# Memory tiles placed between projection tiles in the delta rule's preparation

## What was changed

The list of weight tiles is laid out anew: each of the 6 projection tiles (6 slots) is followed by one memory tile (2 slots), where all 6 projection tiles came first and the 6 memory tiles formed one row. Number and size of the tiles, and the slots of the bodies, stay. The staging buffers now serve both kinds in one ring with one semaphore per buffer, since a memory unit has two stores and a projection unit one. The input for the next chunk's low-rank products is loaded ahead of the slot's other transfers, and its activation on ScalarE stands one slot later, at that slot's end.

```diff
+        env["mem_row"] = mem_row = {j: i for i, j in enumerate(j for j in range(len(dense.tiles)) if dense.tiles[j][1] == "mem")}
...
+        stores_of = lambda u: 1 if dense.units[u][0] in z_tiles else 2
+        def staged_before(i):
+            return 16 * sum(stores_of(u) for u in in_order[i % 2:i:2])
...
                 for h in SLOTS:
+                    for x in at(LORA_AT, h - 2):
+                        if feat(x) == KM - 1 and x < UNITS - 1:
+                            load_loras(chunk_of(x) + 1)
                     if h in dense.load_at:
                         dense.load(sp, dense.load_at[h])
...
-                    for x in at(LORA_AT, h - 2):
-                        if feat(x) == KM - 1 and x < UNITS - 1:
-                            load_loras(chunk_of(x) + 1)
...
                         squares_and_gate(x)
                         if feat(x) == KM - 1:
                             roots(chunk_of(x))
-                            if x < UNITS - 1:
-                                lora_inputs(chunk_of(x) + 1)
...
                     if h in dense.hi_at:
                         dense.split_hi(act, dense.hi_at[h])
+                    for x in at(LORA_AT, h - 2):
+                        if feat(x) == KM - 1 and x < UNITS - 1:
+                            lora_inputs(chunk_of(x) + 1)
...
                     if i >= 2:
-                        dve.wait_ge(S(f"z_stored{i % 2}"), 16 * (i // 2))
-                    tt(staging[i % 2][:], dense.bank(u, dense_banks), rs[:, col:col + n], ALU.mult).then_inc(dense.used, 1)
+                        dve.wait_ge(S(f"staging_stored{i % 2}"), staged_before(i))
+                    if j in z_tiles:
+                        tt(staging[i % 2][:], dense.bank(u, dense_banks), rs[:, col:col + n], ALU.mult).then_inc(dense.used, 1)
+                    else:
+                        tt(kv[i % 2], dense.bank(u, dense_banks), env["mem_rs"][:], ALU.mult).then_inc(dense.used, 1)
...
     begin = 6 * len(tiles)
-    for i, f in enumerate(range(Z_Q, Z_RW)):
-        tiles.append((io["w_in"][f], "x", three(begin + 6 * i)))
-    early, held = 6, CARRY // 2
+    early, held = Z_RW - Z_Q, CARRY // 2
     slots["prepare"] = (begin, begin + 51)
     after = begin + 51
     for i in range(2 * KD):
         if i < early:
-            part = (begin + 36 + 2 * i, begin + 37 + 2 * i)
+            tiles.append((io["w_in"][Z_Q + i], "x", three(begin + 8 * i)))
+            part = (begin + 8 * i + 6, begin + 8 * i + 7)
```

More of the change, by code:

```diff
@@ L817, in stage_prepare @@
         kv = [z[:, 0:NMEM] for z in staging]
-        mem_units = [u for u in sorted(units.values()) if dense.units[u][0] not in z_tiles]
-        env["first_mem_unit"] = first_mem = mem_units[0]
-        z_units = first_mem - min(units.values())
+        in_order = sorted(units.values())
+        stores_of = lambda u: 1 if dense.units[u][0] in z_tiles else 2
+        def staged_before(i):
+            return 16 * sum(stores_of(u) for u in in_order[i % 2:i:2])
         RING = 5
@@ L893, in _ @@
                         j, col, n = dense.units[u]
+                        slot = ring_of[u] % 2
                         sp.wait_ge(dense.used, u + 1)
-                        if u < first_mem:
-                            sp.dma_start(io["z"][z_tiles[j], :, col:col + n], staging[ring_of[u] % 2][:]).then_inc(S(f"z_stored{ring_of[u] % 2}"), 16)
-                        else:
-                            i = u - first_mem
-                            sp.dma_start(io["o_mem"][:, i], kv[i % 2]).then_inc(S(f"kv_stored{i % 2}"), 16)
-                            sp.dma_start(io["kv"][:, i], kv[i % 2]).then_inc(S(f"kv_stored{i % 2}"), 16)
-                    for x in at(LORA_AT, h - 2):
-                        if feat(x) == KM - 1 and x < UNITS - 1:
-                            load_loras(chunk_of(x) + 1)
+                        if j in z_tiles:
+                            sp.dma_start(io["z"][z_tiles[j], :, col:col + n], staging[slot][:]).then_inc(S(f"staging_stored{slot}"), 16)
+                        else:
+                            for dst in (io["o_mem"], io["kv"]):
+                                sp.dma_start(dst[:, mem_row[j]], kv[slot]).then_inc(S(f"staging_stored{slot}"), 16)
                     for x in at(BODY_AT, h - 3):
@@ L907, in _ @@
                 for s in range(2):
-                    sp.wait_ge(S(f"z_stored{s}"), 16 * (z_units // 2))
-                    sp.wait_ge(S(f"kv_stored{s}"), 32 * (len(mem_units) // 2))
+                    sp.wait_ge(S(f"staging_stored{s}"), 16 * sum(stores_of(u) for u in in_order[s::2]))
             @block.gpsimd
@@ L1092, in empty @@
                 def empty(u):
-                    _, col, n = dense.units[u]
+                    j, col, n = dense.units[u]
                     i = ring_of[u]
                     dve.wait_ge(dense.ready, u + 1)
[L1096 to L1103, removed]
-                    if i >= 2:
-                        dve.wait_ge(S(f"z_stored{i % 2}"), 16 * (i // 2))
-                    tt(staging[i % 2][:], dense.bank(u, dense_banks), rs[:, col:col + n], ALU.mult).then_inc(dense.used, 1)
+                    if i >= 2:
+                        dve.wait_ge(S(f"staging_stored{i % 2}"), staged_before(i))
+                    if j in z_tiles:
+                        tt(staging[i % 2][:], dense.bank(u, dense_banks), rs[:, col:col + n], ALU.mult).then_inc(dense.used, 1)
+                    else:
+                        tt(kv[i % 2], dense.bank(u, dense_banks), env["mem_rs"][:], ALU.mult).then_inc(dense.used, 1)
                 for h in SLOTS:
@@ L1336, in stage_windows @@
         units = {s + 1: u for s, (u, second) in dense.half_at.items() if second and START <= s < END}
-        first_unit, first_tile = min(units.values()), env["first_mem_unit"]
+        first_unit, row_of = min(units.values()), lambda u: env["mem_row"][dense.units[u][0]]
         WINDOW_AT = {c: START + 4 + 2 * c for c in range(NCH)}
@@ L1356, in _ @@
                         sp.wait_ge(dense.used, u + 1)
-                        sp.dma_start(io["o_mem"][:, u - first_tile], kv[i % 2][:]).then_inc(S(f"kv_stored{i % 2}"), 16)
-                        sp.dma_start(io["kv"][:, u - first_tile], kv[i % 2][:]).then_inc(S(f"kv_stored{i % 2}"), 16)
+                        sp.dma_start(io["o_mem"][:, row_of(u)], kv[i % 2][:]).then_inc(S(f"kv_stored{i % 2}"), 16)
+                        sp.dma_start(io["kv"][:, row_of(u)], kv[i % 2][:]).then_inc(S(f"kv_stored{i % 2}"), 16)
                     for c in at(WINDOW_AT, h):
```

## What the kernel has to compute

```python
lru_x, lru_y, swa_p, rw, gl = jnp.split(xn @ w_in[l], IN_SPLITS, axis=-1)
...
q, k, v = jnp.split(swa_p, [...], axis=-1)        # windowed attention: Z_Q, Z_K, Z_V
oC, shift, S = rwkv_mix(rw, ...)                   # the delta rule
...
def mem_kv(mem, g, w_mem_kv):
    k, v = jnp.split(rmsnorm(mem, g) @ w_mem_kv, 2, axis=-1)
...
def rwkv_mix(...):
    g = jax.nn.sigmoid(gl) @ g2
    kk = kk / jnp.maximum(jnp.sqrt(jnp.sum(kk * kk, axis=-1, keepdims=True)), 1e-12)
    kh = hs(kf * (1.0 + (a - 1.0) * k_a))
    o, S = rwkv_scan(rf, hs(decay), kh, vh, -kk, kk * hs(a), S0.astype(f32))
    bonus = jnp.sum(rf * kh * r_k, axis=-1, keepdims=True) * vh
```

## The kernel as it stood

| what | value |
| --- | --- |
| time, median of 3 runs | 2712.59 us (2709.65 to 2712.72) |
| span of the profiled execution (its own time is not listed apart from the runs) | 2708.1 us |
| TensorE busy over the span | 2526.5 us (93%) |
| VectorE, ScalarE busy | 1515.1 us (56%), 986.2 us (36%) |
| mean granted TensorE clock, share of full speed | 0.968 |
| preparation: first body's products and last body's products on VectorE | 381.2 and 520.9 us |
| dense matmuls of the projection tiles in the preparation | from 332.2 us on, to 472.4 us |
| dense matmuls of memory tiles, preparation and windows | 473.1 to 645.0 us |

### Its profile

One profiled execution on the slowest core, in us unless ns is written; L12 is line 12 of the kernel. 1 busy time (PEld: TensorE's weight loads), 2 busy tenths in 40 slices (PEclk: granted clock), 3 DMA queues, 4 the chain that ended last, 5 costly groups with the idle time before them and its releaser, 6 DMA issues. The chain is left out here.

```text
span 2708.1 us, 49430 instructions
## 1 busy us (share of the span) xinstructions
PE 2526.5 (93%) x20502; PEld 2373.8 (88%) x20502; DVE 1515.1 (56%) x2355; ACT 986.2 (36%) x1641; POOL 306.4 (11%) x587
## 2 busy tenths in 40 slices
PE   8999989677999999985999987899999999989997
PEld 6999967566999999974999986799999999989997
DVE  5656447544444445445573414488845787368863
ACT  5243157243233323314133202255533554345542
POOL 0111113200000000000002100021111111123310
PEclk9999999878999999997999998999999999999999
DMA  4222256565223333216674327543445344453443
GB/s 156 66 66 81 102 198 232 192 164 151 82 77 114 91 101 91 75 45 196 209 230 133 90 91 270 177 133 126 128 141 166 125 127 131 147 161 125 126 129 94
DMA packets 225103, 361.47 MB, mean 133 GB/s; under 512 B 46368, under 2 KB 163488, under 8 KB 224096
## 3 DMA queue, kind: packets, MB, share of 16 engines
q1 hardware_dynamic: 212496, 333.92, 39.7%
q0 software_dynamic: 6144, 21.24, 2.1%
q10 hardware_dynamic: 6240, 3.15, 0.4%
HBM read 275.77 MB, written 83.38 MB: 133 GB/s over the span
## 5 line engine op out<-in xcount | busy, mean ns | idle before, releaser
L2140 PE MATMUL ffn_bank<-ffn_shared_x_hi,ffn_shared_w_hi 128*128 128x384 f32 x1248 | 421.5, 338 | 17.3 <-DVE ffn_shared_w_lo L2130 9.4
L2140 PE MATMUL ffn_bank<-ffn_shared_x_hi,ffn_shared_w_lo 128*128 128x384 f32 x1248 | 419.3, 336 | 0.0
L2140 PE MATMUL ffn_bank<-ffn_shared_x_lo,ffn_shared_w_hi 128*128 128x384 f32 x1248 | 419.2, 336 | 0.0
L2123 ACT CAST ffn_shared_w_hi<-ffn_shared_w_raw 128x1024 fp32r<-128x1024 f32 (+1 forms) x228 | 234.7, 1030 | 431.4 <-PE ffn_bank L2140 385.5
L2140 PE MATMUL mix_bank<-mix_operand,mix_w_hi 128*128 128x384 f32 x1344 | 347.1, 337 | 28.5 <-DVE mix_operand L2320 27.9
L2130 DVE TENSOR_TENSOR ffn_shared_w_lo<-ffn_shared_w_raw,ffn_shared_w_hi 128x1024 fp32r<-128x1024 f32 (+1 forms) x228 | 272.8, 1197 | 176.6 <-ACT ffn_shared_w_hi L2123 176.6
L2140 PEld LDWEIGHTS mix_bank<-mix_operand,mix_w_hi 128*128 128x128 f32 x1344 | 244.6, 189 | 33.1 <-DVE mix_w_lo L2130 22.3
L2140 PEld LDWEIGHTS ffn_bank<-ffn_shared_x_hi,ffn_shared_w_hi 128*128 128x128 f32 x1248 | 236.2, 189 | 19.8 <-issue 15.5
L2140 PEld LDWEIGHTS ffn_bank<-ffn_shared_x_hi,ffn_shared_w_lo 128*128 128x128 f32 x1248 | 236.2, 189 | 0.7
L2140 PEld LDWEIGHTS ffn_bank<-ffn_shared_x_lo,ffn_shared_w_hi 128*128 128x128 f32 x1248 | 236.1, 189 | 0.0
L2140 PE MATMUL mix_bank<-mix_operand,mix_w_lo 128*128 128x384 f32 x672 | 225.8, 336 | 0.0
(11 more groups left out here) (362 smaller groups left out, 4749.1 us busy)
## 6 DMA issues: line engine op xcount, KB each, us to landing
ffn_shared_w_raw<-in_w_up SPq DMA_DIRECT2D x132, 512.0 KB, 3.5
win_win_raw<-in_w_in SPq DMA_DIRECT2D x52, 512.0 KB, 3.8
ffn_shared_w_raw<-in_w_down SPq DMA_DIRECT2D x48, 512.0 KB, 3.5
scratch_gates<-delta_gates SPq DMA_DIRECT2D x72, 192.0 KB, 4.0
mix_pieces<-scratch_gates SPq DMA_DIRECT2D x72, 192.0 KB, 3.3
ffn_shared_w_raw<-in_w_xo SPq DMA_DIRECT2D x24, 512.0 KB, 3.6
scratch_features<-prepare_a_r_b_k POOLq DMA_DIRECT2D x12, 768.0 KB, 4.2
ffn_shared_w_raw<-in_w_down SPq DMA_DIRECT2D x24, 384.0 KB, 3.2
```

The costliest lines, as they stand in the source:

```text
L2123: act.copy(self.hi[j % self.splits][:, 0:kt], self.raw[j % self.raws][:, 0:kt]).then_inc(self.rounded, 1)
L2140: mm = pe.matmul(bank, w[s][:, k, :], x, start=(start and k == 0 and i == 0), stop=(stop and k == kt - 1 and i == 2), skip_group_check=True)
```

## Expected

TensorE bounds the projection stretch; in the memory row nothing is full and engines wait in a ring. Gains of 11 us (last three bodies) and about 6, less about 2 given back, sum to -15 us: 2698 us, range 2687 to 2709.

## On the chip

The kernel needs nearly the same time, 0.33% more.

| | median us | runs | lowest to highest | ratio to before, 95% interval |
| --- | --- | --- | --- | --- |
| before | 2712.59 | 5 | 2709.65 to 2714.03 | |
| changed | 2722.50 | 5 | 2718.38 to 2727.33 | 1.0033 [1.0020, 1.0046] |

The change makes the kernel slower by 9.9 us, about a third of a per cent, and the interval lies clear of 1. The profiled execution took 2718.38 us with a span of 2716.6 us, the shortest of the five.

What follows compares the result with a forecast made beforehand.

Steps and rivals of the forecast that it cites:

- A memory tile's rest is formed one slot before use, behind a body's work, and TensorE waits for it: Row of memory tiles: weight rests formed behind a body's VectorE work; TensorE waited 20.8 us in six such waits.
- The last three bodies fall from 14.2 to about 10.5 us, 11 us: Last three bodies, in the row before: the time per body falls from 14.2 to about 10.5 us, gaining 11 us.
- About 6 us more from the first three memory tiles' waits and from the clock: First three memory tiles and the clock: a further gain of about 6 us.
- About 2 us of waiting for each of the five projection tiles: Five projection tiles after a short tile: rest formed one slot before use, estimated 2 us of waiting each.
- About 2 us of new waits among the earlier bodies: Earlier bodies: about 2 us of the gain is given back to new waits.
- The five tiles wait 5.8 us each and early bodies slip too, 2718 us: Strongest opposing case, at the five projection tiles: waits of 29 us in place of 20.8, time 2718 us; slower 0.06.

## Review

### Why the prediction was wrong

**The main cause.** The prediction said 2698 us, 15 us faster; the kernel took 2722.5, 9.9 us slower. The late split of weight tiles, which the change was to cure, was handed on whole to other tiles, so nothing was won by it; and a new wait of 7.15 us for the low-rank input made the kernel slower. In the row of memory tiles the stage lost time because a weight tile's rest was formed one slot before use, behind a body's work on VectorE. The new order does not take this away, it hands it on. A projection tile that follows a two-slot memory tile is split just as late, and the dense matmuls' wait for rests went from 20.8 us to 22.5. With those tiles split earlier and ahead of the body's work, the changed kernel falls by 19.3 us, to 2703.2; the same edit on the kernel before, tiles in a row, gives 17.7 us. The late split costs about the same in either order, so alternating had nothing to win there.

**What made it slower and not merely even.** A wait of 7.15 us for the low-rank input is new. SyncE's transfers go out as the kernel lists them. In the new order of tiles the load of a memory tile stands ahead of the low-rank transfer. That load waits until VectorE, behind the first body's scan and keys, has freed the raw buffer; it left at 382.56 us, and the low-rank transfer behind it at 382.9 in place of 372.0. Loaded one slot earlier, ahead of that weight load, it cost 0.41 us of waiting and the kernel fell by 5.1 us (by 7.5 us when the tiles are also split early: 2703.2 to 2695.7). The move of the low-rank lines alone, on the kernel before, changed nothing (0.9998 [0.9987, 1.0008]). The prediction named the low-rank transfer in no term of its sum: it put at nothing, without a reason, what cost 5 to 7.5 us.

**What remains.** With the input early, the kernel is still 1.0015 [1.0006, 1.0025] of before, 4.5 us. The waits for rests are then as long as before (20.4 and 20.8 us by the traces). The granted clock is lower over the stage: by the slices of 24 us from 342 to 546 us its mean is 0.905 against 0.925 before, and no slice has 1.00 where four had it. That the clock accounts for the 4.5 us was not isolated. The runs do point to the late splits: splitting the five tiles early gives 21.7 us on the changed kernel with the input early (2717.4 to 2695.7) and 17.7 on the kernel before, and with both cured the two orders are even. The difference of 4 us is within the noise of these runs. The shared staging ring, the other part of the change, was not put back alone; but the changed kernel keeps it, and comes out even with the row once both waits are cut.

**The steps, one by one.**

- "A memory tile's rest is formed one slot before use, behind a body's work, and TensorE waits for it": right. One of the six waits, 2.82 us, was not the row's but the next stage's. The early split in the row took bodies from 14.2 to 9.8 us.
- "The last three bodies fall from 14.2 to about 10.5 us, 11 us": the number right, 10.2 us and 12.0 us gained, but partly by luck. The ninth body, from which the three are counted, itself came late, 14.3 us after the eighth, and the tenth then followed after only 7.5.
- "About 6 us more from the first three memory tiles' waits and from the clock": not there as named. Those waits (4.51, 3.51 and 0.31 us, ending at 486.7, 497.8 and 503.8) lie inside the last three periods of the kernel before, 478.3 to 520.9, and so were in the 11 us already. Behind the last body 4.6 us were won.
- "About 2 us of waiting for each of the five projection tiles": the mechanism right, the size wrong. They waited 2.10, 4.44, 6.26, 3.04 and 3.87 us, 3.9 on average; the mean of the row, 3.5, was at hand and was cut to 2 because some would have no body's work ahead of them, which held for the first alone.
- "About 2 us of new waits among the earlier bodies": this is the term that failed. The first eight periods went from 12.1 to 15.2 us, 24.6 us more. With 1.7 us at the first body and 12.0 won in the last three, the last body comes 14.3 us later, as the trace shows. The prediction itself read these stretches as full on TensorE, and its five waits of 2 us make 10; its sum charged 2. Three of the five late splits (4.44, 6.26 and 3.04 us of waiting) and the low-rank wait (7.15 us) fall into these periods, 20.9 us in all.
- "The five tiles wait 5.8 us each and early bodies slip too, 2718 us", the strongest case on the other side: its mechanism happened; that its number is close is in part luck, for the waits were shorter (19.7 us in place of 29) and the low-rank wait came on top, which it did not have. It was given 0.06 with every other slower case.

**How a wait costs more than its length.** After the wait of 4.44 us, dense matmuls of 384 columns soon start 0.32 us apart (the lower level of the clock, 1.2 GHz; the granted clock of that stretch of 12 us is 0.86), then 0.175 us where the granted clock is 1.00; the half unit behind the wait took 411.42 - 407.80 = 3.62 us, a later one of the same shape 415.53 - 413.34 = 2.19, so about 1.4 us more. The Trainium skill, "TensorE: Matmul & The Clock Gate", section "Wait — 56ns, not 53.3ns?", gives N / 1.2 GHz for the spacing at the lower level, by which an estimate for 384 columns is 0.32 us; the trace agrees. For the upper level it gives N / 2.4 GHz and about 2.5 ns, an estimate of 0.1625 us; measured here is 0.175, and the measurement decides.

**In-order engines.** ScalarE had the high part ready at 403.72 us, and VectorE formed the rest at 406.53, behind the body it had been given first. The Trainium skill, "DVE: scalar operands, raw-bit mode, write accounting and state across instructions", section "5. Flops that outlive an instruction", says that the DVE's queue is one in-order queue; the trace agrees. The early split is no more than another place in the order of VectorE's work and of ScalarE's; the runs moved both together and do not part them.

### What to carry to other kernels

When a short piece of work makes its neighbour late, look at who comes after it in the new order: mixing short and long tiles may only change which tile waits. With two buffers and fixed slots, a tile is split late because the tile before it is short, whatever its own length, so count the slots ahead for each tile of the new list, and then see what stands before the split in its engine's queue. And when a sum charges less than the waits it names, ask where the rest is to hide: in a stretch that one engine fills, it cannot. A queue that both loads and stores go through has to be read anew as a whole whenever its order changes: a load that waits for a buffer holds everything behind it, here the low-rank input for 11 us.

### What the runs showed that was not expected

The early split of five tiles, which moves two instructions of each ahead of a body's work, gives 17.7 us on the kernel before (0.9935 [0.9914, 0.9956]), more than the 12.7 us by which the waits for rests fell (20.8 to 8.1). The trace of before also has the granted clock at 0.77 and 0.72 in stretches of the row, and with the early split 1.00 and 0.86 at the same times (486 to 498 and 510 to 522 us; the lines are of the kernel before with the early split: length, then busy us of TensorE, its weight loads, VectorE, ScalarE and GpSimd, granted clock, DMA share, GB/s):

```profile
486.00:498.00 12.00, 10.47 (x68) 8.28 (x67) 11.76 (x22) 6.11 (x11) 6.50 (x11) 1.00 1.01 371
510.00:522.00 12.00, 8.16 (x59) 7.92 (x58) 4.21 (x7) 2.85 (x4) 2.79 (x4) 0.86 0.83 296
```

The waits may thus have been paid a second time in clock; the runs do not part the two.
